# Moving small operations and loads between engines and places in a fused decoder layer, and gating the last 512 tokens in two halves of 256

### What is the reference?

```python
mod = silu(c) @ ada_w + ada_b
shift_m, scale_m, gate_m, shift_f, scale_f, gate_f = jnp.split(mod, 6, axis=-1)
h = x * (1.0 + scale_m) + shift_m
# hybrid mixer: z = h @ w_in, cut into cg, xin, bg, q, k, v, g (512 columns each)
u = cg * xin
y_conv = bg * (conv_w[0]*u[t-2] + conv_w[1]*u[t-1] + conv_w[2]*u[t])
q, k = rotary(q), rotary(k) * 128 ** -0.5           # 4 heads of 128
r = head_groupnorm(retention(q, k, v))              # chunks of 128 tokens:
# (scores * decay_mask) @ v + (q * xi) @ state; state = chunk_kv + decay * state
mix = concat([y_conv, silu(g) * r]) @ w_out
x = layernorm(alpha * x + gate_m * mix, ln1_g, ln1_b)
h = x * (1.0 + scale_f) + shift_f
ff = (silu(h @ w_gate) * (h @ w_up)) @ w_down
x = layernorm(alpha * x + gate_f * ff, ln2_g, ln2_b)
```

### What does the change do?

On PE, the k projection of block 0 moves behind the x transposes of block 1 and the first convolution filler; SP delays several loads until w_in pieces 5 and 6 have landed. In the retention loop, POOL computes the shift of the head norm in place of DVE, does both rotation adds ahead of the gate product, and folds w_out at the start of a turn; DVE does both rotations next to each other. In the last group, the centring, scaling and final add of a tile's norm are done one tile later, and DVE alone finishes tiles 14 and 15. Besides, the last 512 tokens of the last group are gated in two parts of 256 tokens, with `dn` steps in between; the chunk's weights are used twice. The diff, with little context and without the allocations and names of semaphores:

```diff
@@ -146,13 +146,19 @@
-    for fi in range(7):
-        P.append(("gu", k, len(loads) - 7 + fi, 2, fi, 3))
-        k += 1
-        if fi % 2 == 0:
-            P.append(("dn", 2, 8 + fi // 2))
-    P.extend(("dn", 2, n) for n in range(12, 16))
+    for part in (1, 2):
+        for fi in range(7):
+            P.append(("gu", k, len(loads) - 7 + fi, 2, fi, 3, part))
+            k += 1
+            if part == 1 and fi % 2 == 0:
+                P.append(("dn", 2, 8 + fi // 2))
+            if part == 2 and fi in (2, 5):
+                P.append(("dn", 2, 12 + fi // 3))
+    P.extend(("dn", 2, n) for n in range(14, 16))
     return P, loads
+PART = {0: slice(0, 512), 1: slice(0, 256), 2: slice(256, 512)}
@@ -323,7 +332,8 @@
         load_first = [min(k for k in range(len(GU)) if GU[k][0] == i) for i in range(len(LOADS))]
-        a_done = {(gi, b): max(k for k in range(len(GU)) if GU[k][1] == gi and GU[k][3] == b) + 1 for gi in range(3) for b in range(4)}
+        a_done = {(gi, b, t): max(k for k in range(len(GU)) if GU[k][1] == gi and GU[k][3] == b and PART[GU[k][4]].start <= 128 * t) + 1
+                  for gi in range(3) for b in range(4) for t in range(4)}
@@ -400,15 +410,14 @@
                 proj_first(t, 0, 4 + t).then_inc(s["pe_qk"], 1)
-            e.wait_ge(d_win[4], 16)
-            for t in range(4):
-                e.wait_ge(s["dve_yc"], t + 1)
-                proj_first(t, 1, t).then_inc(s["pe_qk"], 1)
             for dc in range(8):
-                e.wait_ge(s["dve_rb"], dc + 1)
-                x_group(dc, (dc + 4) % 8)
+                if dc < 4:
+                    e.wait_ge(s["dve_yc"], dc + 1)
+                else:
+                    e.wait_ge(s["dve_rb"], dc - 3)
+                x_group(dc, dc)
@@ -531,11 +540,14 @@
                 for t in range(lo, hi):
-                    e.wait_ge(s["dve_h"], 4 + t + 1)
+                    e.wait_ge(s["dve_rb"], 4 + t + 1)
                     proj_first(t, 3, t).then_inc(s["pe_vg"], 1)
                 fill(it)
+            e.wait_ge(d_win[4], 16)
+            for t in range(4):
+                proj_first(t, 1, t).then_inc(s["pe_qk"], 1)
             e.wait_ge(d_win[5], 16)
@@ -578,8 +590,9 @@
             def gate_up(k):
-                li, gi, fi, b = GU[k]
-                w, pb = wslot(li), 2 * (k % 2)
+                li, gi, fi, b, part = GU[k]
+                w, pb, cs = wslot(li), 2 * (k % 2), PART[part]
+                ncol = cs.stop - cs.start
                 e.wait_ge(d_wgu[w], wcount(li))
@@ -589,7 +602,8 @@
                     for kc in range(8):
-                        ins = e.matmul(ps[pb + gu], lhsT=wgu[w][:, gu, kc, :], rhs=h2T[b][:, kc, :], start=(kc == 0), stop=(kc == 7))
+                        ins = e.matmul(ps[pb + gu][:, 0:ncol], lhsT=wgu[w][:, gu, kc, :], rhs=h2T[b][:, kc, cs],
+                                       start=(kc == 0), stop=(kc == 7))
                     ins.then_inc(s["pe_gu"], 1)
@@ -611,7 +625,7 @@
                 ng = FF_GROUPS[gi][1] - FF_GROUPS[gi][0]
-                e.wait_ge(s["dve_a"], a_done[gi, tb])
+                e.wait_ge(s["dve_a"], a_done[gi, tb, t])
                 e.wait_ge(s["pl_wd"], FF_GROUPS[gi][1])
@@ -684,7 +698,7 @@
             for dc in range(4):
-                h_evac(8 + dc, dc + 4)
+                h_evac(8 + dc, dc)
@@ -715,7 +729,7 @@
             def norm_heads(n):
-                e.wait_ge(s["dve_nmr"], n + 1)
+                e.wait_ge(s["pl_nmr"], n + 1)
                 e.wait_ge(s["pl_yret"], n)
@@ -768,7 +782,9 @@
                     e.wait_ge(s["dve_a"], k - 3)
-                e.activation(out=sgate[k % 4], in_=ps[2 * (k % 2)], func=AF.Silu).then_inc(s["act_si"], 1)
+                cs = PART[GU[k][4]]
+                ncol = cs.stop - cs.start
+                e.activation(out=sgate[k % 4][:, 0:ncol], in_=ps[2 * (k % 2)][:, 0:ncol], func=AF.Silu).then_inc(s["act_si"], 1)
@@ -807,8 +823,8 @@
                     h2_evac(8 * p[1] + 2 * p[2] + 1, pair(p) + 1)
-                elif p[0] == "dn" and p[1] == 2 and p[2] < NT - 1:
-                    x2_norm(p[2])
+                elif p[0] == "dn" and p[1] == 2 and 1 <= p[2] < NT - 1:
+                    x2_norm(p[2] - 1)
@@ -884,11 +900,9 @@
                 rotate(t, t, 4 + t)
-            for t in range(4):
-                rotate(4 + t, t, t)
             for dc in range(4, 8):
                 e.wait_ge(s["pe_x"], 8 + dc + 1)
-                e.tensor_scalar(out=hT[1][:, dc, :], in0=ps[dc - 4], scalar1=modT[:, 8 + dc:9 + dc],
+                e.tensor_scalar(out=hT[1][:, dc, :], in0=ps[dc], scalar1=modT[:, 8 + dc:9 + dc],
                                 scalar2=modT[:, dc:dc + 1], op0=ALU.mult, op1=ALU.add).then_inc(s["dve_h"], 1)
@@ -957,11 +971,6 @@
-            def shift_heads(n):
-                e.wait_ge(s["pl_rstd"], n + 1)
-                e.scalar_tensor_tensor(out=nmr, in0=mv[:, :, 0], scalar=-1.0, in1=rstd, op0=ALU.mult,
-                                       op1=ALU.mult).then_inc(s["dve_nmr"], 1)
             def mask(n):
@@ -973,6 +982,7 @@
                 e.wait_ge(s["dve_bn"], n + 1)
+                e.wait_ge(s["pl_nmr"], n)
                 for h in range(4):
@@ -980,6 +990,8 @@
                 fill(it)
+            for t in range(4):
+                rotate(4 + t, t, t)
@@ -998,12 +1010,8 @@
                     rotate(2 * n, n, 0)
-                if n < 4:
-                    gated(before_vg)
-                shift_heads(n - 1)
-                if n >= 4:
-                    gated(before_vg)
                     rotate(2 * n + 1, n, 1)
+                gated(before_vg)
                 if 12 <= n < 15:
@@ -1013,10 +1021,13 @@
             def glu(k):
-                li, gi, fi, b = GU[k]
+                li, gi, fi, b, part = GU[k]
+                cs = PART[part]
+                ncol = cs.stop - cs.start
                 e.wait_ge(s["pe_gu"], 2 * k + 2)
                 e.wait_ge(s["act_si"], k + 1)
-                e.tensor_tensor(out=aT[:, b, fi, :], in0=ps[2 * (k % 2) + 1], in1=sgate[k % 4], op=ALU.mult).then_inc(s["dve_a"], 1)
+                e.tensor_tensor(out=aT[:, b, fi, cs], in0=ps[2 * (k % 2) + 1][:, 0:ncol], in1=sgate[k % 4][:, 0:ncol],
+                                op=ALU.mult).then_inc(s["dve_a"], 1)
@@ -1027,7 +1038,6 @@
             glu(0)
-            shift_heads(NT - 1)
             for it in FILL[16][2]:
@@ -1066,6 +1076,20 @@
                                        op1=ALU.mult).then_inc(s["dve_lng2"], 1)
+            def finish_x2(n):
+                e.wait_ge(s["dve_mv2"], n + 1)
+                e.wait_ge(s["pl_rstd2"], n + 1)
+                e.wait_ge(d_out[n % 4], 16 * (n // 4))
+                for half in range(2):
+                    hs = slice(half * 512, (half + 1) * 512)
+                    xh = xn3[n % 4][:, hs]
+                    e.scalar_tensor_tensor(out=xh, in0=R[n][:, hs], scalar=l2[n % 2]["mv"][:, 0:1], in1=lng[:, hs], op0=ALU.subtract,
+                                           op1=ALU.mult).then_inc(s["dve_lng2"], 1)
+                    e.wait_ge(s["dve_lng2"], NT - 2 + 2 * (n - NT + 2) + half + 1)
+                    e.scalar_tensor_tensor(out=xh, in0=xh, scalar=l2[n % 2]["rstd"][:, 0:1], in1=lnb[:, hs],
+                                           op0=ALU.mult, op1=ALU.add).then_inc(s["dve_last"], 1)
@@ -1083,17 +1107,14 @@
                     if p[1] == 2:
+                        if 1 <= n < NT - 1:
+                            center_x2(n - 1)
                         e.wait_ge(s["dve_dn"], 2 * NT * 2 + 2 * n + 2)
                         stats(R[n], l2[n % 2], s["dve_bn2"], s["dve_mv2"], n)
-                        center_x2(n)
-            e.wait_ge(s["pl_rstd2"], NT)
-            e.wait_ge(s["dve_lng2"], NT)
-            for half in range(2):
-                xh = xn3[(NT - 1) % 4][:, half * 512:(half + 1) * 512]
-                e.scalar_tensor_tensor(out=xh, in0=xh, scalar=l2[(NT - 1) % 2]["rstd"][:, 0:1], in1=lnb[:, half * 512:(half + 1) * 512],
-                                       op0=ALU.mult, op1=ALU.add).then_inc(s["dve_last"], 1)
+            finish_x2(NT - 2)
+            finish_x2(NT - 1)
@@ -1105,6 +1126,8 @@
                 e.dma_start(out=win[:, j, :, :], in_=win_v[:, :, j * 512:(j + 1) * 512]).then_inc(d_win[j], 16)
+            e.memset(mone, -1.0)
+            e.memset(eps1, LN_EPS)
             e.memset(mhalf, -0.5).then_inc(s["pl_c"], 1)
@@ -1126,7 +1149,7 @@
                     e.wait_ge(normed, n - 1)
-                e.tensor_scalar(out=B["ve"], in0=B["mv"][:, 1:2], scalar1=LN_EPS, scalar2=None, op0=ALU.add).then_inc(ves, 1)
+                e.tensor_tensor(out=B["ve"], in0=B["mv"][:, 1:2], in1=eps1, op=ALU.add).then_inc(ves, 1)
                 e.wait_ge(ves, n + 1)
@@ -1139,16 +1162,19 @@
                 if w >= NW:
-                    e.wait_ge(s["pe_gu"], 2 * a_done[2, 1])
+                    e.wait_ge(s["pe_gu"], 2 * a_done[2, 1, 3])
```

(54 more changed lines are left out.)

### What did one profiled run look like?

The page is one execution under the profiler, slowest core; times in us unless marked ns, Lnnn a source line. Parts: engine busy times, 40 slices in busy tenths (PEclk is TensorE's granted clock), DMA queues, the critical chain, the costliest instruction groups (busy, mean ns, idle before and its releaser), DMA issues.

```text
span 923.7 us, 12679 instructions; the slowest of 8 cores (905.0 to 923.7 us)
## 1 busy us (share of the span) xinstructions
PE 822.4 (89%) x4248; PEld 397.1 (43%) x4248; DVE 453.8 (49%) x752; ACT 221.8 (24%) x385; POOL 330.5 (36%) x302
## 2 busy tenths in 40 slices
PE   2196999988889899799999999999999999999892
PEld 2142545444444444344455444444444444444341
DVE  0144445676475665344746884322123432266667
ACT  1110345333433234353153110011110001122221
POOL 4002233564444354221234560012321016465547
PEclk9587999999988788788999999999999999999897
DMA  9999948744101139023987992026545009964113
GB/s 187 160 169 223 211 83 153 107 73 89 41 24 34 58 98 132 24 70 62 121 112 78 148 164 25 1 69 92 65 72 69 1 24 146 105 90 90 72 46 137
DMA packets 110894, 85.96 MB, mean 93 GB/s; under 512 B 79728, under 2 KB 99440, under 8 KB 110832
## 3 DMA queue, kind: packets, MB, share of 16 engines
q0 software_dynamic: 96720, 39.33, 39.9%
q1 hardware_dynamic: 14112, 45.83, 14.7%
HBM read 116.08 MB, written 8.39 MB: 135 GB/s over the span
## 4 chain that ended last, share of the span: by engine, by line
PE 72%; POOL 7%; DVE 7%; issue 5%; DMA 5%; ACT 3%; another core or an unknown queue 1%; DVEq 0%; POOLq 0%; ACTq 0%
PE ps L592 31%; PE ps L618 13%; PE ps L355 8%; PE ps L364 7%; PE ps L434 6%; DMA arena<-w_in 5%; PE ps L372 3%; POOL arena L1129 1%; POOL arena L1117 1%; PE ps L441 1%; ACT arena L721 1%; DVE arena L896 1%; DVE arena L1058 1%; PE ps L349 1%; DVE arena L962 1%
## 5 line engine op out<-in xcount | busy, mean ns | idle before, releaser
L592 PE MATMUL ps<-arena 128*128 128x512 bf16 x1408 | 313.4, 384 | 4.4 <-DVE arena L1019 4.1
L592 PEld LDWEIGHTS ps<-arena 128*128 128x128 bf16 x1408 | 138.9, 99 | 173.1 <-issue 16.9
L618 PE MATMUL ps<-arena 128*128 128x512 bf16 x704 | 154.4, 379 | 2.6 <-DVE arena L1058 2.6
L1019 DVE TENSOR_TENSOR arena<-ps,arena 128x512 bf16<-128x512 f32 x88 | 60.5, 690 | 188.4 <-PE ps L592 154.5
L771 ACT ACTIVATE arena<-ps 128x512 f32<-128x512 f32 x88 | 51.7, 593 | 281.8 <-PE ps L592 281.7
L618 PEld LDWEIGHTS ps<-arena 128*128 128x128 bf16 x704 | 68.7, 98 | 86.3 <-issue 4.0
L355 PE MATMUL ps<-arena 128*128 128x512 bf16 x384 | 94.8, 400 | 7.7 <-DMA arena<-w_in 3.5
L364 PE MATMUL ps<-arena 128*128 128x512 bf16 x384 | 96.6, 410 | 0.0
L1203 POOL TENSOR_TENSOR arena<-arena 128x1024 bf16<-128x1024 f32 x22 | 52.1, 2368 | 99.3 <-PE ps L618 99.2
L1143 POOL DMA_DIRECT2D arena<-w_gate x37 | 34.8, 940 | 130.8 <-PE ps L592 130.7
L434 PE MATMUL ps<-arena 128*128 128x512 bf16 x256 | 70.0, 429 | 6.5 <-DVE arena L911 4.7
(11 more groups left out here) (84 smaller groups left out, 801.6 us busy)
## 6 DMA issues: line engine op xcount, KB each, us to landing
arena<-x SPq DMA_DIRECT2D x32, 512.0 KB, 6.7
arena<-ada_w POOLq DMA_DIRECT2D x12, 1024.0 KB, 16.3
arena<-w_down SPq DMA_DIRECT2D x22, 512.0 KB, 5.3
arena<-w_gate POOLq DMA_DIRECT2D x37, 256.0 KB, 6.4
arena<-w_up POOLq DMA_DIRECT2D x37, 256.0 KB, 7.3
out<-arena SPq DMA_DIRECT2D x15, 512.0 KB, 2.6
arena<-w_in POOLq DMA_DIRECT2D x7, 1024.0 KB, 64.5
arena<-w_out SPq DMA_DIRECT2D x8, 512.0 KB, 6.5
```

The source lines that it names most:

```text
L592: ins = e.matmul(ps[pb + gu], lhsT=wgu[w][:, gu, kc, :], rhs=h2T[b][:, kc, :], start=(kc == 0), stop=(kc == 7))
L618: ins = e.matmul(ps[pb + half], lhsT=aT[:, tb, fi, t * 128:(t + 1) * 128], rhs=wd_s[:, fi, half * 512:(half + 1) * 512], start=(fi == 0), ...
L1019: e.tensor_tensor(out=aT[:, b, fi, :], in0=ps[2 * (k % 2) + 1], in1=sgate[k % 4], op=ALU.mult).then_inc(s["dve_a"], 1)
```

### How long did it take before?

| | |
|---|---|
| time, median of 2 runs | 922.93 us (921.18 to 924.67) |
| profiled execution: its own time | 925.26 us |
| its span, slowest core (core 6) | 923.7 us |
| spans of the 8 cores | 905.0 to 923.7 us |
| mean granted clock, core 6 and core 5 (the fastest) | 0.928 and 0.958 |
| PE busy | 822.4 us (89% of the span) |
| DVE, POOL, ACT busy | 453.8, 330.5, 221.8 us |
| chain that ended last | PE 72%, POOL 7%, DVE 7%, issue 5%, DMA 5%, ACT 3% |

### What did the forecast say?

The prediction took TensorE, busy for 89% of the span, to bound the kernel. Start 6, retention loop 9 and last group 9 made 24 us off 922.9, so 899 us, with a range of 884 to 914 us.

### What happened to the run time?

The kernel now needs 5.5% less time.

The changed kernel takes 873.42 us (median of 11 runs) where the kernel before, measured beside it, takes 924.43 us (10 runs): a ratio of 0.9454, 95% interval 0.9441 to 0.9466, or 51 us less. In a second measurement, where the kernel before took 911.97 us, the ratio was 0.9592 (0.9572 to 0.9611). So the gain is not the same everywhere, and most of the difference is on the side of the kernel before. The times are medians of all runs, some of which were slower by a lower clock of one die; ratios and intervals compare the other runs alone, so that a ratio is not always the quotient of the two medians beside it.

The account below looks back on a forecast made before the run.

Parts of the forecast that it names:

- the second: Retention loop: ten TensorE waits for GpSimd's rotation add, 13.3 us in all, shrink as the add leaves its chain; 9 us counted.
- nothing for the clock: Retention loop, 300 to 430 us: granted clock only 0.79 with 11 us idle; fewer gaps might raise it, 0 us counted.
- The start: Kernel start: x transposes and first convolution filler fill TensorE's 7.1 us w_in wait, delayed loads free bandwidth; 6 us counted.
- The last group: Last group: 7 us from silu's 4.1 us wait and the low clock after it, plus 2 us at the end; 9 us.
- the tail: End of the last group: halves spread the five down tiles after the last gating, DVE finishes two alone; 2 us counted.

### Why was the prediction wrong?

I forecast 899 us, with 884 to 914 us as the range, and 24 us of gain; it took 873.4 us, a gain of 51. The direction was right. The step that failed is the second: the retention loop, for which I counted 9 us, out of 13.3 us of waits for GpSimd's rotation add, and nothing for the clock. On the slowest cores the loop fell from 285.2 to 249.7 us, 35.5 us; between cores without the long low stretch of the clock (below) it fell from 273.8 to 249.7 us, 24.1 us. The remaining 11.4 us of the loop, and 4.5 us behind it, are that stretch, and no run shows that the change removed it: on another chip, where the kernel before took 912 us, the changed kernel was 36 us faster and not 51.

**The main cause is the retention loop.** With the loop's part of the change alone, the kernel took 885.6 us beside 910.3 for the kernel before: 24.7 us. With that part alone taken back out of the changed kernel, it took 898.3 us, 27.6 us more than the changed kernel with whole gating steps on the same chip, of which the halves, that this kernel kept, are under 2 us. By the traces the part works on three things.

First, in the kernel before, TensorE's q and k transposes waited at the end of a chain that ran through DVE, POOL and ACT: statistics on DVE, rstd on POOL, shift on DVE, normalise on ACT, gate product and rotation add on POOL. The change takes the rotation add out of that chain.

Second, a link of that chain was itself held up. In each of the 12 turns in which GpSimd adds a rotation, the shift on DVE, on four elements per partition, took 1.14 to 1.16 us, and 0.15 to 0.17 us in the four others. It started 0.13 to 0.14 us behind the start of the first rotation add and ended 0.02 to 0.03 us behind its end. One turn of the kernel before, core 5 (timeline), with the wait at the end of the chain:

```profile
162.75 1.25 POOL L1117 TENSOR_TENSOR arena<-arena 128x512 bf16<-128x512 f32 x1
162.87 1.15 DVE L962 SCALAR_TENSOR_TENSOR arena<-arena 128x4 f32<-128x4 f32 x1 [0.46 <-POOL arena L1151]
...
169.33 0.61 PE L486 MATMUL ps<-arena 128*128 128x128 bf16 x8 [1.93 <-POOL arena L1117]
```

The change moves the shift to POOL. What this is worth by itself was not run.

Third, the 2.4 us fold of w_out on POOL at the end of a turn. In the kernel before, the output projection waited 1.7 us for it once, and the last operation of a convolution on DVE, beside it, took 2.91 us in place of 0.75, three times. With the order swapped and the shift on POOL, but the fold left in its place, the fold met a copy of two columns on DVE, which took 2.85 us where it takes 0.15 us, and TensorE waited 3.65 us behind it; it waited 3.2 us for the fold as well.

Run alone, these steps gave little. The order swap took 4.9 us off the kernel (a ratio of 0.9944; 12 us off the loop on most cores), the fold's move gave a ratio of 0.9939, and the swap with the shift on POOL 0.9963. All three together give 0.9734. With the swap alone, TensorE waited for DVE and for the fold instead (3.9, 3.2 and 3.3 us at the longest); with only the fold moved, it still waited 19.5 us for the rotation add, where a core at that clock waited 19.8 us before. Whether the swap and the fold's move would do without the shift was not run.

**Why 13.3 us was the wrong price.** The row was read on core 6, which ran its loop at a granted clock of 0.89. Core 5, in the same execution at 0.96, waited 19.8 us at the same place. Slow matmuls fill part of a wait. I then took a third off the 13.3 for other waits that would end last, instead of asking what total idle time the loop had: 35.0 us on core 5, of which the change took 16.5 us.

**"I count nothing for the clock".** On the slowest core, 25.7 of the loop's 35.5 us were busy time of TensorE (256.95 us before, 231.25 after), so the clock was worth more than the waits. From 285.2 to 273.8 us is the difference between core 6 and core 5 in one and the same kernel, 11.4 us, and 4.5 us more in the stretch behind the loop (152.6 and 148.1 us). Another 7.5 us of TensorE's busy time went from core 5 before to core 5 after, at 0.96 and 0.99. Filling TensorE's waits with matmuls that serve nothing made the kernel before 2.6 us faster (907.7 against 910.3), so the gaps do lower the clock behind them, but by little.

The long stretch is another matter. In the first profile of the kernel before, the granted clock was 0.81 on cores 0 to 3 from about 100 to 255 us and on cores 6 and 7 from about 270 to 425 us, but for short dips, and not on cores 4 and 5. Two windows of core 6 (us, busy us of each engine, clock, DMA share, GB/s):

```profile
340.00:360.00 20.00, 19.51 (x97) 8.98 (x95) 12.60 (x27) 8.26 (x18) 13.58 (x17) 0.81 0.94 124
440.00:500.00 60.00, 60.00 (x311) 31.23 (x310) 36.68 (x51) 23.59 (x33) 18.36 (x24) 1.00 0.84 100
```

TensorE was busy for 98% of the first window, so idle gaps inside it do not explain its clock. The stretch showed on six of eight cores there (loops of 283.6 to 286.8 us) and on none of eight in a later profile of the same kernel (272.5 to 275.7 us); in all ten other profiles, of the kernel before, the changed kernel and those between, the loop's clock was 0.94 or more on every core. No experiment switched it on or off. Why the changed kernel, measured beside the first, doesn't have it, and whether that is the change's doing, stays open. The Trainium skill, page "TensorE: Matmul & The Clock Gate", gives the engine 1.2 and 2.4 GHz in "What's actually happening", and in "Seeing it yourself" a peak-current limiter that holds a whole die at 13/16 of 2.4 GHz. The 0.81 in the rows is 13/16, and core 6's groups of 16 matmuls, which take 3.62 us at full clock, took 4.37 to 4.38 us from 335 to 370 us. That a whole die is held fits cores 0 to 3; cores 4 and 5, of the die of cores 6 and 7, had 0.96 from 300 to 430 us, where those two had 0.79, so it does not fit there.

**The start: right in kind, 6 us forecast, 10.0 us measured.** The wait of 7.1 us for a piece of w_in went, as forecast. Missing was that the 32 matmuls behind that wait took 9.89 us, where the 32 ahead of it took 7.07: 2.8 us of low clock behind a wait. The reordered matmuls and the delayed loads were not run apart, and the size varies: on another chip the changed kernel's cores began their loops at 103.6 to 109.0 us.

**The last group: 9 us forecast, 3.6 us measured.** I had counted 7 us for a wait of 4.1 us and the low clock behind it, and 2 us for the tail. The stage from the first down tile to the last matmul took 355.7 us before and 355.9 us after, and the stretch behind it 16.1 and 12.3 us. The late norm did take the silu out of GpSimd's chain, but it set DVE's centring of a tile and GpSimd's final add of the tile before side by side. This is one pair of them in the changed kernel (timeline):

```profile
802.09 2.34 POOL L1236 TENSOR_TENSOR arena<-arena 128x1024 f32<-128x1024 f32 x1
802.20 3.31 DVE L1077 SCALAR_TENSOR_TENSOR arena<-arena 128x1024 f32<-128x1024 f32 x1
```

The centring took 1.29 us in the mean before and 2.16 us after, over 14 tiles 12 us more of DVE time; and new waits of 2.0, 0.9, 0.8 and 2.7 us stand before single gating or down steps. The halves, the change that the title names, gave nothing: with whole steps in their place the stage and the tail take 366.7 to 366.9 us together over the eight cores, with halves 368.2 to 368.7; in the kernel before, in a later profile, they took 370.1 to 371.4. So the halves cost about 1.6 us, and the late norms and the last two tiles on DVE gave 3 to 5.

**The clock and the range.** I had written that cores already differ by 18 us by the clock, most of which is the stretch above, and then set a range whose low end left room for less than that on top of the gain. The information was there: the fastest core before (905.0 us) showed what the kernel takes at a good clock, and 24 us off that is 881 us, below the low end of 884 that I gave.

### What carries over to other kernels?

Price a wait on the core with the highest clock, and beside it read the total idle time of the stage, not the one row that heads the list: here single parts of such a change, run alone, added up to far less than the whole (ratios of 0.9944 and 0.9939, together with a third 0.9734). Before an operation of 1 or 2 us is put on GpSimd, look at which small DVE operations with both inputs in SBUF will run at that time and who waits for them. And where cores of one execution differ by 2% in the clock, forecast from both ends.

### What did the runs show of the hardware that was not expected?

- The same kernel took 921 us or more in all ten runs of the first measurement and 908 to 917 us in 40 of 47 runs of four later measurements, on four chips. In the two profiles, the difference lies in the loop and just behind it: the loop's clock was 0.87 to 0.89 on six cores of the first and 0.95 to 0.96 on all cores of the later.
- Where a GpSimd operation of 1.25 us ran, a DVE operation on four elements per partition, started 0.13 us behind it, took 1.15 us and not 0.15.
- A GpSimd operation on one element per partition took 1.02 us in the mean as a tensor_scalar (it adds a constant) and 0.22 us as a tensor_tensor with the constant in a tile, 16 times each in the last group:

```profile
L1129 POOL TENSOR_SCALAR arena<-arena 128x1 f32<-128x1 f32 x16 | 16.3, 1019 | 44.9 <-DVE arena L899 44.6
```

```profile
L1152 POOL TENSOR_TENSOR arena<-arena 128x1 f32<-128x1 f32 x16 | 3.5, 217 | 57.5 <-DVE arena L913 57.5
```

- Extra matmuls in TensorE's waits, 44 in all, made a kernel 2.6 us faster.
- 32 matmuls of 256 columns, each with its own weights, took 3.66 us, where 16 of 512 columns took 3.62: halving the columns cost TensorE almost nothing. In the last group TensorE waited 2.0, 0.9, 0.8 and 2.7 us before single steps, with the halves in place.
